# Mixer levels of a chunked bidirectional RWKV-7: the transposed inverse built in the banks, an identity product accumulated on TensorE, masks on VectorE

**Profile.** How to read it: one execution, slowest core, us unless ns; L and a number is a source line. 1 busy time by engine, 2 the same in 40 slices (tenths; PEclk the granted TensorE clock), 3 DMA queues, 4 the chain that set the end, 5 groups by cost and what they waited for, 6 DMA issues and landing times. The chain is left out here.

```text
span 1800.8 us, 34185 instructions
## 1 busy us (share of the span) xinstructions
PE 1660.0 (92%) x12595; PEld 1347.3 (75%) x12596; DVE 1502.3 (83%) x1716; ACT 1116.8 (62%) x1098; POOL 285.2 (16%) x188
## 2 busy tenths in 40 slices
PE   5999678877979799999999999999999999999993
PEld 4887467666857478888888888888888888888882
DVE  3654776877567589999999999999999999999994
ACT  4342453432432477777777777777777777777773
POOL 0000352423300202111211111111112111211110
PEclk9999798999979599999999999999999999999997
DMA  5321100100033799999999999999999999999993
GB/s 163 96 88 44 35 28 3 29 9 21 14 136 135 249 352 374 364 381 382 371 366 381 381 370 374 382 384 357 381 379 379 359 382 372 380 364 380 381 374 110
DMA packets 207615, 473.06 MB, mean 263 GB/s; under 512 B 18743, under 2 KB 29445, under 8 KB 207341
## 3 DMA queue, kind: packets, MB, share of 16 engines
q1 hardware_dynamic: 197164, 442.51, 66.7%
q0 software_dynamic: 9792, 27.28, 6.8%
q10 hardware_dynamic: 576, 2.10, 0.3%
HBM read 454.12 MB, written 26.08 MB: 267 GB/s over the span
## 5 line engine op out<-in xcount | busy, mean ns | idle before, releaser
L1995 DVE TENSOR_TENSOR moe_w_lo<-w_raw,moe_w_hi 128x2048 fp32r<-128x2048 f32 x384 | 867.4, 2286 | 51.3 <-ACT moe_w_hi L1991 50.5
L1991 ACT ACTIVATE moe_w_hi<-w_raw 128x2048 fp32r<-128x2048 f32 x384 | 735.7, 1917 | 118.4 <-PE bank L2012 114.4
L2009 PE MATMUL bank<-moe_w_hi,moe_x_hi 128*128 128x512 f32 x1024 | 406.1, 397 | 1.0 <-DVE moe_w_lo L1995 1.0
L2012 PE MATMUL bank<-moe_w_lo,moe_x_hi 128*128 128x512 f32 x1024 | 400.4, 391 | 0.0
L2010 PE MATMUL bank<-moe_w_hi,moe_x_lo 128*128 128x512 f32 x1024 | 399.7, 390 | 0.0
L2012 PEld LDWEIGHTS bank<-moe_w_lo,moe_x_hi 128*128 128x128 f32 x1024 | 192.7, 188 | 41.2
L2009 PEld LDWEIGHTS bank<-moe_w_hi,moe_x_hi 128*128 128x128 f32 x1024 | 192.9, 188 | 40.5 <-DVE moe_w_lo L1995 1.2
L2010 PEld LDWEIGHTS bank<-moe_w_hi,moe_x_lo 128*128 128x128 f32 x1024 | 193.1, 189 | 38.2
L2074 POOL DMA_INDIRECT moe_x_gathered<-hn_rows,moe_gather_rows x32 | 71.1, 2221 | 890.9 <-DVE moe_gather_rows L2062 889.9
L2009 PE MATMUL bank<-moe_w_hi,moe_a_hi 128*128 128x512 f32 x512 | 208.8, 408 | 1.4 <-DVE moe_a_lo L2046 1.4
L2012 PE MATMUL bank<-moe_w_lo,moe_a_hi 128*128 128x512 f32 x512 | 200.1, 391 | 0.0
(11 more groups left out here) (326 smaller groups left out, 2235.3 us busy)
## 6 DMA issues: line engine op xcount, KB each, us to landing
w_raw<-in_expert_w_up SPq DMA_DIRECT2D x512, 512.0 KB, 8.9
w_raw<-in_expert_w_down SPq DMA_DIRECT2D x256, 512.0 KB, 8.8
proj_w_raw<-in_w_in SPq DMA_DIRECT2D x36, 384.0 KB, 3.2
mixer_bias_table<-in_att_bias SPq DMA_DIRECT2D x16, 256.0 KB, 2.6
x<-in_w_o SPq DMA_DIRECT2D x8, 512.0 KB, 5.1
sum_rows<-x SPq DMA_DIRECT2D x5, 512.0 KB, 5.3
x<-in_x ACTq DMA_DIRECT2D x4, 512.0 KB, 6.3
x<-in_x SPq DMA_DIRECT2D x4, 512.0 KB, 4.4
```

Source lines behind the costliest of these rows:

```text
L1991: act.activation(w_hi[:, j % RING, :], raw[:, j % RAW, :], ACT.Copy).then_inc(hi_w[j % RING], 1)
L1995: eng.tensor_tensor(w_lo[:, j % RING, :], raw[:, j % RAW, :], w_hi[:, j % RING, :].bitcast(F32), ALU.subtract)\
L2009: pe.matmul(out, s_hi[:, k, :], w_hi[:, j % RING, w], start=first, stop=False)
L2012: ins = pe.matmul(out, s_hi[:, k, :], w_lo[:, j % RING, w], start=False, stop=ends)
```

**Timings so far.**

| | before |
|---|---|
| time, median of 3 (range) | 1805.07 us (1803.65 to 1807.13) |
| the profiled execution's own time; its span | 1802.53 us; 1800.8 us |
| third trip, start of the W product (L865) at levels 2, 3, 4, 5, 6 | 386.17, 394.19, 404.42, 411.70, 424.46 us; the product behind the levels (L896) at 430.02 |
| fourth trip, the same | 462.86, 469.80, 476.47, 483.76, 491.04 us; L896 at 495.83 |
| window 386 to 430 us: busy PE / DVE / ACT / POOL | 34.94 / 35.35 / 19.54 / 21.27 us, granted clock 0.88 |
| window 461 to 496 us: the same | 32.86 / 16.42 / 15.45 / 16.57 us, granted clock 0.95 |
| L658, GpSimd masks N: 40 in 228 to 503 us | 54.4 us busy, mean 1376 ns |
| L641, GpSimd adds the mask to the bias table: 15 | 23.6 us busy, mean 1576 ns |
| L1260, X += Z on VectorE: 40 | 26.8 us busy, mean 686 ns |
| L1168, qr product on VectorE: 6 / L1167, the same shape: 6 | mean 1760 ns / 687 ns |
| DMA share in 380 to 458 us | 0.05 |

**Computes.**

```
def step(S, inp):                       # per direction, head; N = 64, T = 512
    r_t, w_t, k_t, v_t, kk_t, akk_t = inp
    sa = jnp.einsum('zbhij,zbhj->zbhi', S, kk_t)
    S = S * w_t[..., None, :] - sa[..., :, None] * akk_t[..., None, :] + v_t[..., :, None] * k_t[..., None, :]
    return S, jnp.einsum('zbhij,zbhj->zbhi', S, r_t)
_, ys = lax.scan(step, S0, xs)

# attention, per block of rows
s = jnp.einsum('brchd,bricjhd->bhrcij', q_blk, k_win) * scale + bias
p = jax.nn.softmax(s.reshape(s.shape[:4] + (kh * kw,)), axis=-1).reshape(s.shape)
out = jnp.einsum('bhrcij,bricjhd->brchd', p, v_win)
```

**Patch.** The W product now takes the unmasked N, and VectorE applies the level's mask while it copies W out, for both groups. At levels 2 to 5 a second block of products writes X^T·... straight in transposed form into the upper half of the same banks, and a product of X with the identity is accumulated onto it, so the bank holds the new XT; ScalarE copies it to XT. X itself is got from XT by transposes that stand after the next level's W product, through one bank (5), and ScalarE copies it. VectorE adds Z to X at level 6 only. The bias table carries the attention mask already in the input, laid out on the host; GpSimd keeps the copies and `key_products`.

```diff
@@ trip_banks
+        if i >= 1:
+            for g in range(2):
+                use(("T", lv, g), 5)
         if i >= 2:
             use(("aO", i - 2), 7)
-        for g in range(2):
-            use(("Z", lv, g), 2 * g)
...
-            use(("aS", i), 4 + i % 2)
+            use(("aS", i), 4)
...
@@ gpsimd
-            def level(it, i, g):
-                pool.tensor_tensor(flat(NTl[g][:, :, :, :]), flat(NTm[:, g, :, :, :]), wide(lvmask[i + 1]), ALU.mult)\
-                    .then_inc(ntl, 1)
...
-                for i in range(LV):
-                    if i < LV - 1:
-                        for g in range(2):
-                            pool.wait_ge(wf[g], 2 * (LV * it + i) + 2)
-                            level(it, i + 1, g)
-                        table(NPAIR * it + i + 1)
-                    if nxt and i == 2:
-                        key_products(it + 1, 0)
                 if nxt:
+                    key_products(it + 1, 0)
                     q_window(it + 1)
                     key_products(it + 1, 1)
@@ tensor
+                def with_n(i, g):
+
+                    for n in range(4):
+                        for b in range(2):
+                            for h in range(2):
+                                ins = pe.matmul(banks[half[b], 2 * g + h, L * n:L * n + L], NTm[half[h], g, n, b, :],
+                                                XT[g][half[h], n, b, :], start=True, stop=True)
+                                if n == 3 and b == 1:
+                                    ins.then_inc(wf[g], 1)
+
+                def with_x(g):
+
+                    for step in range(2):
                         for n in range(4):
                             for h in range(2):
                                 for b in range(2):
...
+                                    rhs = W1[g][half[b], n, h, :] if step == 0 else ident2[half[b], :]
+                                    at = 4 * L + L * n
+                                    ins = pe.matmul(banks[half[h], 2 * g + b, at:at + L], X[g][half[b], n, h, :], rhs,
+                                                    start=(step == 0 and n == 0), stop=(step == 1 and n == 3))
+                                    if step == 1 and n == 3 and h == 1:
+                                        ins.then_inc(zf[g], 1)
+
+                for i, lv in enumerate(range(2, NLEV + 1)):
+                    for g in range(2):
+                        if i == 0:
...
+                        else:
+                            pe.wait_ge(xtd[g], (LV - 1) * it + i)
+                        with_n(i, g)
+                        if i:
+                            turn(("T", lv, g), XT[g])
+                    if i >= 2:
+                        values(i - 2)
+                    for g in range(2):
+                        pe.wait_ge(w1d[g], LV * it + i + 1)
+                        if i:
+                            copied(("T", lv, g))
+                        if lv < NLEV:
+                            with_x(g)
+                        else:
...
                         if g == 0 and i >= 1:
                             turn_probs(i - 1)
                     if i < NPAIR:
                         scores(i)
-                    if lv < NLEV:
-                        turn(lv)
@@ scalar
                 for i, lv in enumerate(range(2, NLEV + 1)):
                     if i:
                         for g in range(2):
-                            take(flat(XT[g]), ("T", lv - 1, g))
+                            take(flat(X[g]), ("T", lv, g))
                         soft(i - 1)
-                    act.wait_ge(wf[1], 2 * (LV * it + i) + 2)
-                    act.activation(W1[1][:, :, :, :].rearrange("p n h t -> p h n t"),
-                                   banks[:, 2:4, 0:4 * L].rearrange("p h (n t) -> p h n t", t=L), ACT.Copy)\
-                       .then_inc(w1d[1], 1)
+                    if lv < NLEV:
+                        for g in range(2):
+                            act.wait_ge(zf[g], 2 * ((LV - 1) * it + i) + 2)
+                            act.activation(XT[g].rearrange("p n b t -> p b n t"),
+                                           banks[:, 2 * g:2 * g + 2, 4 * L:8 * L].rearrange("p b (n t) -> p b n t", t=L), ACT.Copy)\
+                               .then_inc(xtd[g], 1)
@@ vector
-                    dve.wait_ge(wf[0], 2 * (LV * it + i) + 2)
-                    dve.tensor_copy(W1[0][:, :, :, :].rearrange("p n h t -> p h n t"),
-                                    banks[:, 0:2, 0:4 * L].rearrange("p h (n t) -> p h n t", t=L)).then_inc(w1d[0], 1)
+                    for g in range(2):
+                        dve.wait_ge(wf[g], 2 * (LV * it + i) + 2)
+                        dve.tensor_tensor(W1[g][:, :, :, :].rearrange("p n h t -> p h n t"),
+                                          banks[:, 2 * g:2 * g + 2, 0:4 * L].rearrange("p h (n t) -> p h n t", t=L),
+                                          lvmask[i + 1].unsqueeze(1).unsqueeze(1).to_broadcast([P, 2, 4, L]), ALU.mult)\
+                           .then_inc(w1d[g], 1)
...
-                    for g in range(2):
-                        key = ("Z", lv, g)
...
+                    if lv == NLEV:
+                        for g in range(2):
+                            key = ("Z", g)
...
```

More of the change, by code:

```diff
@@ L436, in trip_banks @@
         if i < NPAIR:
-            use(("aS", i), 4 + i % 2)
-        if lv < NLEV:
-            for g in range(2):
-                use(("T", lv, g), 2 * g + 1)
+            use(("aS", i), 4)
+    for g in range(2):
+        use(("Z", g), 2 * g)
     for g in range(2):
@@ L491, in mixer @@
         tab = sb("bias_table", [P, 2, 2 * ROWS, KC])
-        mask = sb("mask_table", [P, NT, KC])
         nmax = sb("neg_max", [P, NPAIR, 2])
@@ L525, in mixer @@
         NTm = sb("nt", [P, 2, 4, 2, L])
-        NTl = [sb(f"nt_level{g}", [P, 4, 2, L]) for g in range(2)]
         X = [sb(f"x{g}", [P, 4, 2, L]) for g in range(2)]
@@ L556, in mixer @@
         qwd = sem("q_window_done")
-        tabd = sem("table_done")
         maxd = sem("max_done")
@@ L569, in mixer @@
         x1 = sem("x1_done")
-        ntl = sem("nt_level_done")
         wf = [sem(f"w_filled{g}") for g in range(2)]
         w1d = [sem(f"w1_done{g}") for g in range(2)]
+        zf = [sem(f"z_filled{g}") for g in range(2)]
+        xtd = [sem(f"xt_done{g}") for g in range(2)]
         gd = sem("decays_done")
@@ L616, in _ @@
             lora_parts(0)
-            sp.dma_start(mask[:, :, :], ext["c_att_mask"].rearrange("p (t k) -> p t k", t=NT)).then_inc(c_in, 16)
             lora_parts(1)
@@ L634, in _ @@
             pool.memset(reset[:, :].rearrange("p (c t) -> p c t", t=L)[:, :, 0:1], 0.0).then_inc(rst, 1)
[L635 to L643, removed]
             def key_products(m, z):
@@ L652, in key_products @@
                 pool.tensor_tensor(AD[z][:, :], aa[:, z, :], E3[:, :], ALU.mult).then_inc(prodp, 1)
-            wide = lambda ap: ap.unsqueeze(1).to_broadcast([P, 8, L])
-            flat = lambda ap: ap.rearrange("p n h t -> p (n h) t")
-            def level(it, i, g):
-                pool.tensor_tensor(flat(NTl[g][:, :, :, :]), flat(NTm[:, g, :, :, :]), wide(lvmask[i + 1]), ALU.mult)\
-                    .then_inc(ntl, 1)
             def trip(it, nxt):
                 previous_trip(pool, it)
-                for g in range(2):
-                    key = ("NT", g)
-                    pool.wait_ge(B.free_sem(key), B.after(it, key))
-                    level(it, 0, g)
                 if it == 0:
@@ L697, in _ @@
             q_window(0)
-            table(0)
             for z in range(2):
@@ L719, in bank @@
                     return Q.tile(key)
-                pe.wait_ge(c_in, 48)
+                pe.wait_ge(c_in, 32)
                 dst = bank(("ks",))
@@ L831, in trip, with turn @@
                 done(ins, ("K",))
[L833 to L845, removed]
+                def turn(key, src):
+                    dst = bank(key)
+                    for n in range(4):
+                        ins = pe.transpose(dst[:, P * n:P * n + P], src[:, n, :, :].rearrange("p a t -> p (a t)"), ident[:, :])
+                    done(ins, key)
+                for g in range(2):
+                    pe.wait_ge(x1, 2 * it + g + 1)
+                    turn(("T", 1, g), X[g])
                 if nxt:
@@ new lines, in with_x @@
+                                    ins = pe.matmul(banks[half[h], 2 * g + b, at:at + L], X[g][half[b], n, h, :], rhs,
[5 more added lines that the diff above has]
+                        if i == 0:
+                            copied(("T", 1, g))
+                            copied(("NT", g))
+                            if g == 1:
+                                copied(("K",))
+                        else:
[13 more added lines that the diff above has]
+                            key = ("Z", g)
+                            dst = bank(key)
+                            for n in range(4):
```

(34 more changed lines are left out.)

**Effect.** The edit saved 1.1% of the run time.

The changed kernel takes 1785.53 us (median of 4 runs, 1782.73 to 1788.49) against 1804.94 us before: 19.4 us less, a ratio of 0.9891 with a 95% interval of [0.9872, 0.991]. The profiled execution is the slowest of the four, 1788.49 us with a span of 1786.7 us. Its span is 14.1 us shorter than the one before; a second trace of the same kernel, from a faster execution, has a span of 1782.9 us, 17.9 us shorter.

What follows compares the result with a forecast made beforehand. VectorE was taken to pace the levels in three trips with preparation, TensorE's order in the last. Gains of 3 x 7.9 + 2 = 25.7 us, less some 4 for collisions, gave 22 us: 1783 us, range 1774 to 1793.

Steps and rivals of the forecast that it cites:

- The main mechanism: Levels of three trips with preparation: GpSimd's masks stretch VectorE's preparation, 1.18 for 0.17 us per 8-column operation, delaying W's copy.
- the gain of the levels: Mixer's five levels, all four trips: 3 x 7.9 + 2 = 25.7 us saved, before collisions are taken off.
- the 4 us taken off for collisions: Whole kernel: some 4 us deducted from the 25.7 us gain for collisions that could not be placed, leaving 22 us.
- the new order of the products: Mixer levels: add, transposes and copy of XT no longer stand between scores and next W product; no separate size given.
- The levels of a trip with preparation: Three trips that prepare the next: levels of about 5, 7.5, 8.5, 8 and 7 us, 36 for 43.9.
- The forecast gain of 7.9 us a trip: Five levels in each of the three trips with preparation: 36 us instead of 43.9 us.
- a loss of 1 us through the single bank: Level 4: the second transpose waits for the first copy from bank 5, losing about 1 us.
- 1.5 us behind VectorE: Level 6: expected to lose about 1.5 us behind VectorE.
- the worth of the new chain: Mixer levels: add, transposes and XT copy leave the path between scores and next W product; no separate size given.
- The other half of the argument: TensorE's level products: second plus identity product, on all four quadrants, take some 1.3 us for 1.11, no real change.
- The last trip: Fourth trip's levels, where TensorE's order sets the pace at 7.29 us a level: 31 us for 33.
- The way in which it would have ended slower: X and identity products at 1.11 us a block: 32 group-levels lose some 1.1 us each, about 1812 us; slower, chance 0.04.

**Why the prediction was right, and where its steps were not.**

The forecast was 1783 us in a range of 1774 to 1793, and 1785.5 us was measured. The main mechanism was right; that the number came out within 3 us is partly luck, for the gain of the levels was put 6.6 us too high (25.7 for 19.1 us in the traces), the 4 us taken off for collisions were met by something else, and the new order of the products, which was counted as a gain, cost time.

**The main cause of the gain** is that GpSimd no longer works beside VectorE in the levels. The forecast said that VectorE's preparation of the next trip was stretched by GpSimd's masks, and that the copy of W waits behind it. That was right. In a trip with preparation TensorE waited 6.4 to 6.8 us for VectorE's copies of W before and 2.8 us after. With GpSimd's work taken away and the old products, adds and transposes kept, the kernel took 1775.85 us, 28.3 us less than before (ScalarE's copy of the other group's W had gone to VectorE in it, too, but TensorE had waited for that copy only 0.4 to 0.7 us a trip). With GpSimd's work put back beside the changed chain, unread by anyone, it took 1808.95 us, 25.0 us more than without, and the waits for W were back at 7.0 to 7.4 us: all of the gain was gone. It is no wait of TensorE for the masks: in that kernel nothing waits for them inside the levels. It is VectorE that stands still: an 8-column copy takes 1055 ns beside the busy GpSimd and 172 ns without, the scan 1866 ns and 1219 ns. The waits are not all of it. Of the 8.3 us that the third trip's levels gained, TensorE stood idle 4.7 us less and was busy 3.7 us less, at a granted clock of 1.00 for 0.88; the forecast had no term for the clock.

The Trainium skill, "SBUF — State Buffer", section "Who interferes with whom", says that a VectorE instruction with two SBUF inputs contends with a GpSimd instruction that reads SBUF, that one in a 2-port mode contends with GpSimd, and that whichever issued first holds the shared ports for its whole instruction. The traces agree: the stretched operations read both operands from SBUF or copy within it, they lose up to 1 us each (1.18 for 0.17 us), which is less than the 1.27 us that a GpSimd mask lasts undisturbed. The page also says that a VectorE instruction with at most one SBUF input, outside the 2-port modes, does not contend. The traces agree here too: the masked copy of W, one operand in the banks, takes 685 ns beside the busy GpSimd and 684 ns without it.

**The levels of a trip with preparation** were forecast as 5, 7.5, 8.5, 8 and 7 us, 36 together. They came out as 4.6, 8.5, 7.6, 7.9 and 6.9 us, 35.5 together, in the second and third trip. The forecast gain of 7.9 us a trip took the third trip's 43.9 us for all three. The first two had 42.5 us before, and the first trip after had 37.9 us (36.6 us in the second trace); the three gains are 4.5, 6.9 and 8.3 us, 19.8 in place of 23.7. At level 4 the forecast had a loss of 1 us through the single bank, where the second transpose waits for the first copy: in the third trip that wait is 0.47 us. At level 6 it had 1.5 us behind VectorE: the wait for VectorE's copy of W is 0.79 us, with the old chain and the free GpSimd 0.56 us, and the level is 1.3 us longer than there because transposes of X now stand in it.

**The step that failed is the worth of the new chain.** The forecast counted as a gain that add, transposes and the copy of XT "no longer stand between scores and the next W product". Against the kernel with the old chain and the same free GpSimd, the kernel with the new chain takes 8.1 us more (1783.91 against 1775.85 us). Of the 8.0 us between the traces' spans, 3.7 us lie in the levels (141.2 against 137.5 us in all four trips), 3.0 us between the trips, where the clock was lower, and 2.0 us ahead of the first trip; what follows the last levels is 0.8 us shorter. Only the first are the chain's own beyond doubt, but even by them it is a loss. In the third trip it wins 1.4 us at level 2 (4.6 against 6.0 us), where there are no transposes, and loses 0.7 at level 3, 0.3 at level 4, 0.1 at level 5 and 1.3 at level 6. The reason is that the add and the 0.25 us waits for XT went, but TensorE kept its work: it is busy 31.1 us in these levels with the new chain and 31.0 us with the old one, for the transposes of X still stand in its order. It stands idle 4.4 us with the new chain (2.8 us for VectorE's copies of W, the rest for ScalarE's exps and copy of X) and 3.4 us with the old one (2.6 us for W). The other half of the argument was right: the product with W and the one with the identity cost what the old product did, 0.51 + 0.47 us from start to start against 1.04 us, since a block that visits all four pairs of operand half and bank half takes 0.65 to 0.70 us and one that visits two takes 1.11 to 1.15 us. So a level of the last trip kept its TensorE work and could only lose the 0.25 us that TensorE waited for the copy of XT. That such work is on the path was shown by one more block for each group at levels 2 to 5: 0.47 us a block, 32 blocks, 15 us, and the kernel 19.6 us slower; the kernel also had 1.0 to 2.2 us a trip in which TensorE stood still at its blocks for no reason that the trace shows.

The Trainium skill, "TensorEngine Tiling (Array Packing)", section "64×64 Mode (4 tiles)", lists four tiles, one for each pair of operand half and bank half. The durations above agree: going round all four takes about half of the time from start to start that going round two takes (0.47 to 0.51 against 1.04 us).

**The last trip** was forecast at 31 us for 33 and took 33.7 us. Level 2 gains 1.1 us there (5.8 for 6.9 us), for it has no transposes now; it is not the mask, since with the old chain and no masks on GpSimd the level takes 7.0 us. Level 3 loses 0.7, and there TensorE's next weight load waits 0.71 us for ScalarE's exps before the probabilities can be transposed; and level 6 loses 1.25 us. At level 6 the new order puts the transposes of X in front of the last product, where the old order ended with the product and had no transposes at this level:

```profile
478.20 0.69 PE L825 MATMUL bank<-mixer_xt,mixer_nt 64*64 64x64 f32 x32
...
478.83 0.66 PE L804 MATMUL bank<-ident,mixer_xt 128*128 128x128 f32 x4
...
479.42 0.69 PE L825 MATMUL bank<-mixer_xt,mixer_nt 64*64 64x64 f32 x32
...
480.17 0.66 PE L804 MATMUL bank<-ident,mixer_xt 128*128 128x128 f32 x4
...
481.60 1.15 PE L870 MATMUL bank<-mixer_x,mixer_w 64*64 64x64 f32 x32
```

This is the timeline of the kernel after; the last product starts 3.4 us into the level, and the rows show no wait of TensorE ahead of it. In the kernel before it starts 2.2 us into the level.

**The 4 us taken off for collisions** were about the right size by luck. What came back was 4.5 us between the trips, where the granted clock was 0.81, 0.81 and 0.90 after and 0.86, 1.00 and 1.00 before, and 2.9 us ahead of the first trip, where the input projection, which the change doesn't touch, already ended 3.3 us later; the end of the kernel was 2.5 us shorter. Between the trips the same code took 34.3 us at a clock of 1.00 and 36.7 us at 0.81.

**The way in which it would have ended slower**, all products at 1.11 us a block, did not occur: the blocks took 0.69 and 0.65 us. Its price was also added up wrongly, for 32 times 1.1 us on top of 1783 us is 1818 us and not 1812. More work on TensorE's path was the right thing to fear: with one more block for each group at levels 2 to 5 the kernel took 1803.48 us.

**What to carry to other kernels.**

When a change has two parts, price each alone before believing the sum: here relieving GpSimd alone gave 28 us, and with the new order of the products added 19 to 20 us were left. Small operations show contention best: an 8-column operation of 1 us is a wait, and the same operation beside an idle GpSimd tells how long. What such waits cost is read at the engine that waits for their result: here TensorE, 6.4 to 6.8 us a trip. Work moved "off the chain" is free only if it leaves the engine whose order sets the pace; a transpose that moved to another place of TensorE's program still costs its time, and at the last level it costs it in full.

**What the runs showed of the hardware that was not expected.**

The granted clock falls in the stretches between the levels, where TensorE is often idle, and takes some 2.4 us with it (34.3 us at 1.00, 36.7 us at 0.81). In the changed kernel's second trace TensorE was busy 2.4 of 4 us from 348 to 352 us; from 352 to 364 us it had 1.2 GHz, and from 368 us on 2.4 GHz again. In the kernel before it was busy 2.5 to 2.6 us of every 4 us from 360 to 372 us, in the same code, and kept 2.4 GHz throughout. So the same code kept the clock in one trace and lost it in another; what decides is open.

The input projection, whose instructions and order are the same in all these kernels, ended later in both traces of the changed kernel: its last matmul starts at 178.8 and 179.1 us, against 175.5 us before and 174.7 to 175.7 us in the three kernels of the experiments. Its matmuls follow each other at 0.233 us there and at 0.229 us before, at a granted clock of 1.00 in both (41 starts from 169.72 to 179.05 us, 26 starts from 169.74 to 175.46 us). The 2.0 us of the 8 us between the changed kernel and the one with the old chain that lie ahead of the first trip begin there. The two kernels with the new chain that had GpSimd's work put back, or one more block, do not show it, so it is not the chain; its cause stays open.
